# The LRU half of the output projection with the tokens cut as 512, 512 and 8 columns instead of three times 344

## What was changed

The eight units ("ol", m) take the tokens as 512, 512 and 8 columns: the two halves of the prompt, each filling a PSUM bank, and the 8 decode tokens in the third bank. The count of matmuls and of columns stays. VectorE reads such a set in two instructions, one of two banks of 512 and one of 8 columns, where it was one of three times 344. All other units keep three times 344.

```diff
--- before.py
+++ after.py
@@ -14,6 +14,8 @@
 T = PROMPT + DEC
 CHUNKS = 3
 CH = T // CHUNKS
+EVEN = tuple((c * CH, CH) for c in range(CHUNKS))
+BANKS = ((0, 512), (512, 512), (PROMPT, DEC))
 DM, DFF = 1024, 2816
 KT = DM // P
 FT = DFF // P
@@ -547,15 +549,15 @@
                     pe.wait_ge(set_free[s], n)
                 return sets[s]
 
-            def nine(out, u, k, hi, lo, kx, first, last):
+            def nine(out, u, k, hi, lo, kx, first, last, cuts=EVEN):
                 s = u % 2
                 for n, (w, x) in enumerate(((w_hi, hi), (w_hi, lo), (w_lo, hi))):
-                    for c in range(CHUNKS):
-                        end = pe.matmul(out[:, c, 0:CH], w[s][:, k * P:(k + 1) * P], x[:, kx, c * CH:(c + 1) * CH],
+                    for c, (at0, wide) in enumerate(cuts):
+                        end = pe.matmul(out[:, c, 0:wide], w[s][:, k * P:(k + 1) * P], x[:, kx, at0:at0 + wide],
                                         start=(first and n == 0), stop=(last and n == 2))
                 return end
 
-            def products(name, hi, lo, hooks=None, ready=None, base=0):
+            def products(name, hi, lo, hooks=None, ready=None, base=0, cuts=EVEN):
                 u, _, nk = plan.units[name]
                 out = bank_set(name)
                 pe.wait_ge(split, u + 1)
@@ -564,7 +566,7 @@
                         hooks[k]()
                     if ready is not None:
                         pe.wait_ge(ready, base + k + 1)
-                    end = nine(out, u, k, hi, lo, k, k == 0, k == nk - 1)
+                    end = nine(out, u, k, hi, lo, k, k == 0, k == nk - 1, cuts)
                 end.then_inc(used, 1)
 
             def sums(name, tot, adds):
@@ -741,7 +743,7 @@
                 products(("z", t), u_hi, u_lo, hooks)
             for m in range(KT):
                 products(("ol", m), l_hi, l_lo, {4: lambda: sums("ssd1", t1, 3)} if m == 3 else None,
-                         l_split if m == 0 else None)
+                         l_split if m == 0 else None, cuts=BANKS)
             pe.wait_ge(s_split, KT)
             for m in range(KT):
                 u = plan.u(("os", m))
@@ -1256,7 +1258,10 @@
                 low(s_lo[:, k, :], s_hi[:, k, :], xbc[:, 4 + k, :], V_SSD + k, s_hi_done, k + 1, s_split)
             for m in range(KT):
                 dve.drain()
-                scaled(("ol", m), rstd[:], tl)
+                s, n = AT["ol", m]
+                dve.wait_ge(used, U(("ol", m)) + 1)
+                dve.tensor_tensor(halves(rstd[:, 0:PROMPT]), sets[s][:, 0:2, :], halves(tl[:, 0:PROMPT]), ALU.mult)
+                dve.tensor_tensor(rstd[:, PROMPT:T], sets[s][:, 2, 0:DEC], tl[:, PROMPT:T], ALU.mult).then_inc(set_free[s], 1)
                 dve.wait_ge(x3_landed[m], 16)
                 dve.drain()
                 dve.tensor_tensor(f2.x[:, m, :], f2.x[:, m, :], rstd[:], ALU.add)
```

## The computation

```python
x = x + 0.5 * swiglu(rmsnorm(x, ffn1_norm), ffn1_w_gate, ffn1_w_up, ffn1_w_down)
u = rmsnorm(x, mix_norm)
proj = u @ w_in
...
lru_out = rmsnorm(h * jax.nn.gelu(lru_y.astype(f32)), lru_out_norm).astype(x.dtype)
...
x = x + jnp.concatenate([lru_out, ssd_out], axis=-1) @ w_out
x = x + 0.5 * swiglu(rmsnorm(x, ffn2_norm), ffn2_w_gate, ffn2_w_up, ffn2_w_down)
```

## Baseline

| what | value |
|---|---|
| median of 3 runs | 2350.11 us (2346.47 to 2350.14) |
| profiled execution, its own time | 2347.34 us |
| its span in the profile | 2345.6 us |
| mean granted TensorE clock | 0.991 of full speed |
| PE (TensorE matmuls) busy | 2263.4 us, 96%, 14361 records |
| PEld (weight loads) busy | 2202.6 us, 94%, 14361 records |
| DVE (VectorE) busy | 1036.1 us, 44% |
| POOL (GpSimd) busy | 796.9 us, 34% |
| ACT (ScalarE) busy | 411.7 us, 18% |

### One profiled run, no edit

How to read it: one execution, slowest core, us unless ns; L and a number is a source line. 1 busy time by engine, 2 the same in 40 slices (tenths; PEclk the granted TensorE clock), 3 DMA queues, 4 the chain that set the end, 5 groups by cost and what they waited for, 6 DMA issues and landing times.

```text
span 2345.6 us, 31849 instructions
## 1 busy us (share of the span) xinstructions
PE 2263.4 (96%) x14361; PEld 2202.6 (94%) x14361; DVE 1036.1 (44%) x750; ACT 411.7 (18%) x415; POOL 796.9 (34%) x442
## 2 busy tenths in 40 slices
PE   7999999999999998899999989999999999999995
PEld 7999999999999898788788989999999999999995
DVE  6422123211334569867778565683231132212234
ACT  4100000000102221145454440121000001000011
POOL 4223332223323246534334543222223332223320
PEclk9999999999999999999999999999999999999998
DMA  4111111111113222211010422111111111111111
GB/s 146 46 46 46 46 46 53 46 46 46 46 40 105 99 73 108 92 41 48 30 41 30 162 82 75 49 43 53 46 46 46 46 46 54 46 46 46 43 42 78
DMA packets 46200, 138.87 MB, mean 59 GB/s; under 512 B 7528, under 2 KB 13160, under 8 KB 46064
## 3 DMA queue, kind: packets, MB, share of 16 engines
q1 hardware_dynamic: 44912, 135.78, 17.9%
q10 hardware_dynamic: 1152, 1.05, 0.2%
HBM read 118.19 MB, written 18.79 MB: 58 GB/s over the span
## 4 chain that ended last, share of the span: by engine, by line
PE 84%; DVE 9%; ACT 3%; DVEq 2%; issue 1%; DMA 0%; POOL 0%; POOLq 0%; SPq 0%; ACTq 0%
PE set L554 79%; DVE conv_out L1079 2%; DVE gate_a L1192 1%; DVE state L1091 1%; DVEq L1159 1%; PE set L726 1%; DVE state_add L1093 1%; PE pair L726 1%; DVEq L1194 1%; PE set L574 1%; PE pair L679 1%; DVE conv_in L978 0%; DVEq L1174 0%; DVE small L1095 0%; PE pair L709 0%
## 5 line engine op out<-in xcount | busy, mean ns | idle before, releaser
L443 POOL TENSOR_SCALAR w_hi<-w_raw 128x1024 fp32r<-128x1024 f32 (+1 forms) x188 | 218.6, 1163 | 1354.5 <-PE set L554 1302.1
L445 POOL TENSOR_TENSOR w_lo<-w_raw,w_hi 128x1024 fp32r<-128x1024 f32 (+1 forms) x188 | 456.7, 2429 | 28.6 <-issue 1.3
L554 PE MATMUL set<-x_hi,w_hi 128*128 128x344 f32 x2112 | 450.2, 322 | 12.2 <-DVE x_lo L982 12.2
L554 PE MATMUL set<-x_lo,w_hi 128*128 128x344 f32 x2112 | 448.8, 321 | 0.0
L554 PE MATMUL set<-x_hi,w_lo 128*128 128x344 f32 x2112 | 446.8, 320 | 0.0
L554 PEld LDWEIGHTS set<-x_hi,w_hi 128*128 128x128 f32 x2112 | 356.8, 189 | 12.9 <-issue 10.2
L554 PEld LDWEIGHTS set<-x_lo,w_hi 128*128 128x128 f32 x2112 | 358.2, 189 | 0.0
L554 PEld LDWEIGHTS set<-x_hi,w_lo 128*128 128x128 f32 x2112 | 352.8, 188 | 0.0
L978 DVE TENSOR_TENSOR up<-set,rstd 128x1032 f32<-128x1032 f32 x43 | 53.0, 1233 | 419.7 <-PE set L554 419.7
L554 PE MATMUL set<-u_hi,w_hi 128*128 128x344 f32 x864 | 200.8, 341 | 26.8 <-DVE lru_in L978 9.4
L554 PE MATMUL set<-h_lo,w_hi 128*128 128x344 f32 x1056 | 224.2, 320 | 0.0
(11 more groups left out here) (223 smaller groups left out, 2407.2 us busy)
## 6 DMA issues: line engine op xcount, KB each, us to landing
w_raw<-in_gate_up SPq DMA_DIRECT2D x88, 512.0 KB, 3.5
w_raw<-in_w_in SPq DMA_DIRECT2D x36, 512.0 KB, 3.6
w_raw<-in_down SPq DMA_DIRECT2D x32, 512.0 KB, 3.5
w_raw<-in_w_out SPq DMA_DIRECT2D x16, 512.0 KB, 3.7
w_raw<-in_down SPq DMA_DIRECT2D x16, 384.0 KB, 3.2
x<-in_xt SPq DMA_DIRECT2D x8, 516.0 KB, 8.2
x_kept<-x SPq DMA_DIRECT2D x8, 516.0 KB, 4.8
mixed<-power SPq DMA_DIRECT2D x8, 516.0 KB, 2.7
```

Source lines behind the costliest of these rows:

```text
L443: pool.tensor_scalar(w_hi[s][:, 0:n], w_raw[s][:, 0:n], 1.0, 0.0, ALU.mult, ALU.add)
L445: pool.tensor_tensor(w_lo[s][:, 0:n], w_raw[s][:, 0:n], w_hi[s][:, 0:n].bitcast(F32), ALU.subtract).then_inc(split, 1)
L554: end = pe.matmul(out[:, c, 0:CH], w[s][:, k * P:(k + 1) * P], x[:, kx, c * CH:(c + 1) * CH], start=(first and n == 0), stop=(last and n = ...
```

## Forecast, written ahead of the run

TensorE was taken to bound the kernel where the change acts; 144 triples at 92 to 106 ns more (13.2 to 15.3 us) plus some 1.3 us of the second unit gave 14.5 to 16.6 us: 2364.5 us, range 2358 to 2368.

## On the chip

The kernel now needs 0.70% more time.

With the cut of 512, 512 and 8 the kernel took 2364.47 us (median of 6 runs, 2363.24 to 2367.21), against 2348.85 us for the kernel before in 6 runs: 15.6 us more, a ratio of 1.0070 with a 95% interval of 1.0057 to 1.0083. The profiled execution took 2363.24 us at a span of 2361.5 us (2347.34 and 2345.6 before).

A forecast was written before the change was run, and what follows sets the result against it.

The forecast's parts named there:

- the forecast's own sum of 14.5 to 16.6 us: LRU units: 144 triples, each 92 to 106 ns longer, give 13.2 to 15.3 us; the second unit adds some 1.3 us.
- TensorE bounds the stretch: From 1403.3 us the chain runs on the products alone, at full granted clock: 158 ns per 344-column matmul, 474 ns per triple.
- six units show in full: Six of the eight LRU units lie in the TensorE-bound stretch, 144 triples, each 92 to 106 ns longer.
- the first is swallowed by the wait for split weights: The first LRU unit is ahead of a 6.2 us wait for split weights, which swallows its growth.
- the load after the 8-column matmul, not the one before it, is bare: In each LRU triple, the load following the 8-column matmul adds 110 ns; that matmul's own load hides behind a 512-column matmul.
- the pair of 512 takes between 456 and 470 ns: Two 512-column matmuls per LRU triple: 470 ns if all time goes with columns, 456 ns with a fixed 15 ns per matmul.
- the added VectorE instruction is hidden: The split VectorE read adds an instruction of 8 columns, hidden except perhaps once.
- of the second unit's growth some 1.3 us show: Second LRU unit grows 2.2 to 2.5 us; 1.1 us is free before the VectorE read releasing the third, some 1.3 show.
- the two ways in which the sum had taken it: LRU matmul time: all with columns, or a fixed 15 ns per matmul beyond one column per 2.4 GHz cycle.

## Review

### Why the prediction was right, and where a term was off

The main cause: the kernel lost 15.6 us because the weight load that follows each 8-column matmul has nothing to hide behind. TensorE bounds this stretch, and every matmul has a weight load of its own. A triple of matmuls went from 474 to 575 ns. With the 8-column matmuls left out, the two 512-column ones took 465 ns and the whole kernel was as fast as before (2348.75 against 2348.31 us), so each 8-column matmul costs 110 ns. With only the load behind it cut from 128 to 32 columns of weights, the triple fell to 496 ns and the kernel to 2355.22 us: three quarters of that load are worth 79 of the 110 ns.

The forecast was 2364.5 us, the median 2364.47. That they agree to 0.03 us is luck: the forecast's own sum of 14.5 to 16.6 us gives 2364.6 to 2366.7 us on the 2350.11 us known for the kernel before, whose median of six runs then came out at 2348.85. Point by point:

- That TensorE bounds the stretch, that six units show in full and that the first is swallowed by the wait for split weights: right. The wait went from 6.2 to 3.8 us, and the last four and a half of these units (108 triples) grew by 11.07 us, about 102 ns each.
- That the load after the 8-column matmul, not the one before it, is bare, for about 110 ns, read from the gate matmuls of 8 columns: right. Cutting the 8-column matmul's own load to 32 columns of weights left the triple at 575 ns; cutting the next one took 79 ns off and left 31. The Trainium skill, TensorE: Matmul & The Clock Gate, section LDWEIGHTS (loading the stationary operand), says that a load's time goes by its columns of weights, columns over 1.2 in ns; that would be 107 ns for 128 and 27 ns for 32 (an estimate by that rule), and the runs roughly agree with 110 and 31 ns.
- That the pair of 512 takes between 456 and 470 ns: right, 465 ns. Per column it is slightly cheaper than 344 (232 ns for 512 columns, 158 for 344), but with its 8 columns fewer the pair is only 9 ns shorter than three times 344, a twelfth of the bare load.
- That the added VectorE instruction is hidden: right. TensorE waits for no VectorE read there any more; the second LRU unit now ends after the read for which the third used to wait 1.1 us.
- That of the second unit's growth some 1.3 us show: too small. From its start to the sum of squares inside the fourth unit, 60 triples and the gap took 31.34 us before (1389.24 to 1420.58 us) and 37.72 us after, 6.4 us more. The 36 triples behind the second unit are 3.6 us of that at 101 ns each, so the second unit brought 2.7 us. The step that failed in this pair of profiles is the price of its triples, which was taken at full clock. The windows show the granted clock there, first before, then after (busy us of TensorE, count, clock, DMA share, GB/s):

```profile
1387.70:1389.20 1.50, 0.00 (x0) 0.50 0.61 250
1389.20:1391.00 1.80, 1.76 (x6) 0.50 0.45 132
1391.00:1392.00 1.00, 1.00 (x6) 0.50 0.87 238
1392.00:1394.00 2.00, 2.00 (x13) 0.92 0.75 289
```

```profile
1387.70:1389.20 1.50, 1.50 (x4) 0.50 0.24 63
1389.20:1391.00 1.80, 1.80 (x7) 0.50 0.91 280
1391.00:1392.00 1.00, 1.00 (x6) 0.50 0.95 380
1392.00:1394.00 2.00, 2.00 (x7) 0.50 0.10 39
```

  In both kernels TensorE had stood still for the weights and found half the clock, 1.2 GHz, when it went on. Before, part of that time passed while it still waited, and some three triples fell into it; after, it went on 1.5 us earlier, found half the clock until 1394 us, and six triples fell into it. The timelines, before and after, give the price of one:

```profile
1389.24 1.20 PE L554 MATMUL set<-lru_hi,w_hi 128*128 128x344 f32 x3 [6.21 <-POOL w_lo L445]
1390.24 1.06 PE L554 MATMUL set<-lru_lo,w_hi 128*128 128x344 f32 x3
1391.10 1.06 PE L554 MATMUL set<-lru_hi,w_lo 128*128 128x344 f32 x3
1391.96 0.81 PE L554 MATMUL set<-lru_hi,w_hi 128*128 128x344 f32 x3
```

```profile
1387.69 1.20 PE L556 MATMUL set<-lru_hi,w_hi 128*128 128x512 f32 x3 [3.83 <-POOL w_lo L447]
1388.75 1.21 PE L556 MATMUL set<-lru_lo,w_hi 128*128 128x512 f32 x3
...
1394.08 0.80 PE L556 MATMUL set<-lru_hi,w_hi 128*128 128x512 f32 x3
```

  After, the starts are 1.06 us apart, against 0.575 us at full clock, so six such triples cost 2.9 us more than at full clock. The three before cost 1.3 us more (2.72 us from the first start to the fourth, instead of 1.42). The difference of 1.6 us accounts for the 1.4 us of the second unit's growth that the sum lacked. How much of it belongs to the change stays open: by the granted clock of 1 us windows, TensorE worked at half the clock behind this wait for 3.1 us before and 6.6 us after, but for 5.6 us with 32 columns of weights in the 8-column matmul's own load, whose triples take the same time as the change's, and for 3.0 to 4.6 us in the other three kernels of the experiments.

From the second unit to the last SSD matmul the profiled pair thus differs by 17.55 us. The changed kernel came to its LRU units 1.5 us earlier in that execution, in code that is the same in both, and the spans differ by 15.9 us; the medians of 6 runs each differ by 15.6 us, where the prediction had 14.5 to 16.6. That the sum still held in this pair is thus in part luck, by such shifts ahead of the units: over the six profiled kernels the second unit starts between 1387.7 and 1392.9 us.

### What to carry to other kernels

Where every matmul brings its own weight load, cut a row of columns so that each matmul is at least as long as the load behind it. Here a load of 128 columns of weights took 110 ns, which a matmul of 344 or 512 columns hides whole, one of 120 columns about half, and one of 8 columns next to nothing. Filling two PSUM banks to the last column and leaving a rest of 8 columns cost 15.6 us here against an even cut, and a cut of 456, 456 and 120 still 10.4 us; before cutting so, look for a short matmul already in the trace and read the distance of the loads around it.

### What the runs showed of the hardware beyond that

- A load for all 128 rows of the array runs under a matmul that uses the same rows: the even cut ran a matmul each 158 ns, less than the 110 ns of a bare load plus 143 ns for its columns (an estimate of one column per cycle at 2.4 GHz; at half that clock three matmuls of 344 columns took 0.86 us, one cycle a column). The Trainium skill, TensorE: Matmul & The Clock Gate, section The mechanism of its Part 3, says in one place that loads overlap with matmuls in flight only where their row groups differ, and in another that a load into a background weight buffer is pulled ahead as well. This trace is in line with the second and not with the first: load and matmul both had all 128 rows, and a matmul still came each 158 ns.
- The time of an fp32r matmul in an unbroken row lay between the two ways in which the sum had taken it: 158 ns for 344 columns and 232 ns for 512 make 0.44 ns a column and about 6 ns fixed. By these, 456 columns take 207 to 208 ns (an estimate), and 2 x 208 + 110 = 526 ns is also what a triple of the cut of 456, 456 and 120 measured.
- At half the granted clock the bare load costs double as well: there a triple of 512, 512 and 8 columns took 1.06 us and one of three times 344 took 0.86 us, 0.20 us apart, against 0.10 us at full clock (575 and 474 ns).
